# The low parts of all weight tiles move from GpSimd to VectorE

## The chip, the cores and the metric

The kernel runs on one core of one Trainium2 chip. The metric is device time in microseconds (us) for one execution, the median over runs. The engines are TensorE (PE; PEld are its weight loads), VectorE (DVE), ScalarE (ACT), GpSimd (POOL) and SyncE (SP, which issues most transfers). Each engine takes its own instructions in the order in which the program writes them, and engines wait for each other by semaphores.

## The reference

It is one inference step of a hybrid backbone with two layers, 640 tokens (512 latent, 128 context) of 1024 channels in float32. Cut to what matters here:

```python
for layer in range(DEPTH):                     # DEPTH = 2
    h = x * (1 + scale) + shift                # adaLN modulation from c / c_ctx
    u = h @ w_in                               # one combined input projection
    hy = hyena(u[hyena part])                  # two long convolutions, by FFT:
        # zf = rfft(z); cf = rfft(circ); y = irfft(zf * cf); z = gate * (y + z * skip)
    da = differential_attention(u[q, k, v])
    ml = latent_attention(u[q_lora, kv_lora, rope])
    for b, branch in enumerate((hy, da, ml)):
        branch = branch * silu(u[path b])
        merged += sigmoid(u[merge gate b]) * (branch @ w_branch[b])
    f = merged @ w_out
    x = layer_norm(ALPHA * x + g_ada * f)
```

The products with `w_in`, `w_branch` and `w_out` are matrix products at float32 precision.

## The kernel before

**Weights and their two parts.** The weights are cut into 98 tiles per layer of 128 output columns, 196 in all: 148 of 128x1024 (eight blocks of 128 input channels, `KD`) and 48 of 128x512 (the branch projections `mbranch`, four blocks, `CT`). TensorE multiplies in a reduced float32 format (fp32r), so a tile W is written as W = Wh + Wl: `Wh` is W rounded to that format, formed by ScalarE (`high_part`, its copies are recorded at L1129), and `Wl` is the difference W - Wh, formed by GpSimd (`low_part`; its subtraction `minus` is recorded at L1758). The activations are split in the same way (`Hh`/`Hl`, `BRh`/`BRl`, `MGh`/`MGl`).

**A tile on TensorE.** `project` multiplies a tile with the 640 tokens in two halves of 320. For each block it takes Wh with the high part of the activations (L769) and Wh with the low part (L770). Then it waits for the semaphore `w_lo` and takes the last third, Wl with the high part (L774). Wh and Wl have two buffers each (tile n uses n % 2), W has three (`NW`): SyncE's load of tile g waits for `w_lo` of tile g - 3 (L622).

**One list of steps.** For each layer there is one list `STEPS[l]`, and each engine walks it in order and does its own share of each step. A step is for example `conv 4` (an input tile of the Hyena branch), `zdft 4` (the last spectral step of a long convolution) or `inv 0` (an inverse transform). The table `UPTO` says at which place of the list the parts of the next tile are formed: at the step of tile n for tile n + 1 if the two are at most two steps apart, else at the step behind tile n. Before a low part its engine waits for ScalarE's high part of this tile (`w_hi`) and for TensorE to be through with tile n - 2 (`tile_done`).

**A layer's order.** Modulation and the transposed input (`ht`), with conv 0 and 1 among them (`two`); conv 2 and 3; the filters' spectra (`filt`, `fdft`); the first long convolution: `zt`, `zdft 0` to `zdft 4`, conv 4 to 7, `inv 0` to `inv 3`; then the second one, with `filt` steps and conv 8 to 11 ahead, `zdft 5` to `zdft 9`, path 0 to 3, `inv 4` to `inv 7`; queries, keys and values; differential attention, with gate and branch tiles (`mgate`, `mbranch`) between its steps; latent attention, likewise; the last paths, gates and branches; the output projection (`wo`) and the layer norm (`ln`).

In the list the relevant stretch of the first long convolution is: `... zdft 3, zdft 4, conv 4, conv 5, conv 6, conv 7, inv 0, inv 1 ...`. At `zdft 4` (and `zdft 9`) VectorE multiplies the spectra in one run of instructions: `product` (L1802 to L1807), two instructions for the mixed columns (L1539, L1540), and `product` again on 512 columns. The inverse transform (L960) waits for its end (`y_ready`, set at L1542). The short convolution on VectorE, ahead of and behind it, is L1496 to L1498.

**Other lines that come up.** L1393 is the row maximum of the softmax, L1400 to L1403 its weights for the differential attention, L1597 and L1598 multiply a branch tile by its gate and add it to the sum `MG`, L1486 forms `Hl` for odd blocks on VectorE, L1522 makes a filter, L1623 belongs to the rotary positions, L1750 is the normalisation at a layer's end.

Of the kernel before, what the change touches and what calls it, by code (L numbers as in the profile page):

```python
# [18 lines left out]
KD = D // 128  # L19
NT = NTOK // 128  # L20
HY, HY_FFN, POS = 512, 64, 33
CT = HY // 128
# [172 lines left out]
STEPS = [layer_steps(l) for l in range(DEPTH)]  # L195
# [5 lines left out]
def owned(kind, i):  # L201

    first = {"conv": T_HY, "path": T_PATH, "mgate": T_MERGE, "qk": T_Q, "v": T_V, "dqkv": T_DQ, "kr": T_KR}
    if kind in first:
        return [("in", first[kind] + i)]
    if kind == "mbranch":
        return [("br", i)]
    return [("out", i)] if kind == "wo" else []
# [4 lines left out]
TILE_AT = {}  # L213
for g_, (l_, kind_, i_, _) in enumerate(STREAM):
    TILE_AT.setdefault((l_, kind_, i_), g_)
NW = 3
NP = 5

SPLIT = [(kind, i) for kind, i in STEPS[0] if owned(kind, i)]
# [60 lines left out]
           w_hi=NSPLIT, w_lo=NSPLIT, up_ready=12, conv_ready=12, farg_ready=2, hid_ready=2, decay_ready=10,  # L280
# [27 lines left out]
def upto_table():  # L308


    table = {}
    for l in range(DEPTH):
        steps = [(n, step) for n, step in enumerate(STEPS[l]) if step[0] not in ("gmod", "nmod", "cload", "mload")]
        places = [n for n, (_, step) in enumerate(steps) if step in SPLIT_AT]
        table[l, STEPS[l].index(("ht" if l == 0 else "lam", 0))] = 2
        for n, (a, b) in list(enumerate(zip(places, places[1:])))[1:]:
            table[l, steps[a if b - a <= 2 else a + 1][0]] = n + 2
    return table


UPTO = upto_table()
# [55 lines left out]
def build(nc, A, O):  # L377

    f32, f32r = mybir.dt.float32, mybir.dt.float32r
    ALU = mybir.AluOpType  # L380
# [7 lines left out]
    with ctx:  # L388
        at = [(nc.sbuf_base + 31) // 32 * 32]

        def sb(name, shape, dtype=f32, over=None):

            if over is None:
                over = at[0]
                at[0] += -(-int(np.prod(shape[1:])) * 4 // 32) * 32
                assert at[0] <= nc.sbuf_usable_end, name
            return nc.alloc_sbuf_tensor_at(name, shape, dtype, offset=over)
# [7 lines left out]
        W = sb("W", [128, NW, KD, 128])  # L405
        Wh = sb("Wh", [128, 2, KD, 128], f32r)
        Wl = sb("Wl", [128, 2, KD, 128], f32r)
# [128 lines left out]
        sems = {}  # L536
# [34 lines left out]
        def after(name, l, count):  # L571

            return sems[name], l * PER[name] + count
# [6 lines left out]
        def filled(l, kind, i, j=0):  # L580

            s, u, _ = SLOT[l, kind, i, j]
            return full[s], u + 1
# [9 lines left out]
        def tile_done(l, n):  # L593

            l, n = (l, n) if n >= 0 else (l - 1, n + NSPLIT)
            return filled(l, "two", 0, n) if n < 2 else filled(l, *SPLIT[n])
# [17 lines left out]
        def _(sp):  # L614
            def weight(g):

                l, step, i, (kind, n) = STREAM[g]
                if g >= NW:
                    lb, sb_, ib, (kb, _) = STREAM[g - NW]
                    sp.wait_ge(*after("w_lo", lb, SPLIT_AT[sb_, ib] + 1))  # L620
                src = A[{"in": "w_in", "br": "w_branch", "out": "w_out"}[kind]][l, n]
                sp.dma_start(W[:, g % NW, 0:src.shape[1], :], src).then_inc(w_here[g % NW], 16)  # L622
# [750 lines left out]
        def _(dve):  # L1373
            def link(ins):

                chain["dve"] += 1
                ins.then_inc(dve_chain, 1)
                dve.wait_ge(dve_chain, chain["dve"])
# [3 lines left out]
            def own(name):  # L1382

                signalled[name] = signalled.get(name, 0) + 1
                return sems[name], signalled[name]

            TT, TS, STT = dve.tensor_tensor, dve.tensor_scalar, dve.scalar_tensor_tensor
# [8 lines left out]
            def da_weights(l, u):  # L1396
# [6 lines left out]
                STT(e[:, 0, 0:n], e[:, 1, 0:n], s[:, 6:7], e[:, 0, 0:n], ALU.mult, ALU.add).then_inc(sems["da_p"], 1)  # L1403
                dve.wait_ge(*own("da_p"))

            def ml_weights(l, u):

                n, s, e = keysn(u), st[:, u % (LAG + 1)], Em[u % (LAG + 1)]
                dve.wait_ge(*after("ml_exp", l, u + 1))
                link(dve.reciprocal(s[:, 4:5], s[:, 2:3]))  # L1410
                TS(e[:, 0:n], e[:, 0:n], s[:, 4:5], None, ALU.mult).then_inc(sems["ml_p"], 1)
                dve.wait_ge(*own("ml_p"))
# [12 lines left out]
                return dve.memset(raw[:, :, 643:644], 0.0)  # L1425

            for l in range(DEPTH):
                for kind, i in STEPS[l]:
                    if kind == "pmod":
                        dve.wait_ge(*filled(l, kind, i))  # L1430
                        ps = slot(l, kind, i)
# [4 lines left out]
                    elif kind in ("gmod", "nmod"):  # L1436
                        n = MODS[l].index((kind, i))
# [62 lines left out]
                    elif kind in ("ffn", "nffn"):  # L1500
                        dve.wait_ge(*filled(l, kind, i))
                        ps = slot(l, kind, i)
                        a, k = rr[:, 0], rr[:, 1]
# [20 lines left out]
                    elif kind in ("fdft", "zdft"):  # L1524
                        n = 10 * (i // 5) + 5 * (kind == "zdft") + i % 5
# [59 lines left out]
                    elif kind == "mbranch":  # L1585
                        n_, d = divmod(i, KD)
                        g = 12 * n_ + 4 + d
# [44 lines left out]
                    elif kind == "da_score":  # L1632
# [5 lines left out]
                        n = keysn(i)  # L1638
# [75 lines left out]
                    elif kind == "ml_score":  # L1714
# [3 lines left out]
                        if i:  # L1718
                            ml_weights(l, i - 1)
                    elif kind == "ml_ptrans" and i == MH * NT - 1:  # L1720
                        ml_weights(l, i)
                    elif kind == "xt":
                        dve.wait_ge(*filled(l, kind, i))
# [30 lines left out]
        @block.gpsimd  # L1754
        def _(pool):
            def minus(out, in_, high):

                return pool.tensor_tensor(out, in_, high.bitcast(f32), ALU.subtract)  # L1758

            def low_part(l, n):  # L1760
                g = TILE_AT[(l, *SPLIT[n])]
                pool.wait_ge(*after("w_hi", l, n + 1))
                if l or n >= 2:
                    pool.wait_ge(*tile_done(l, n - 2))
                k = CT if SPLIT[n][0] == "mbranch" else KD
                minus(Wl[:, n % 2, 0:k, :], W[:, g % NW, 0:k, :], Wh[:, n % 2, 0:k, :])\
                    .then_inc(sems["w_lo"], 1)

            for l in range(DEPTH):
                split = 0  # L1770
                for place, (kind, i) in enumerate(STEPS[l]):
                    while split < UPTO.get((l, place), 0):
                        low_part(l, split)
                        split += 1
                    if kind == "ht" and i % 2 == 0:
                        pool.wait_ge(*after("h_hi", l, i + 1))
                        minus(Hl[:, i, :], th[:, 0], Hh[:, i, :]).then_inc(sems["h_even"], 1)
                    elif (kind == "path" and i >= CT) or (kind == "inv" and i >= 4):
                        n_ = i if kind == "path" else i - 4
                        c = i % CT  # L1780
                        pool.wait_ge(*after("br_hi", l, n_ + 1))
                        minus(BRl[:, c, :], th[:, c % 2], BRh[:, c, :]).then_inc(sems["gate_used"], 1)
                    elif kind == "mbranch" and i >= 2 * KD:
                        d = i - 2 * KD
                        m = MG[:, NTOK * d:NTOK * d + NTOK]
                        pool.wait_ge(*after("mg_hi", l, d + 1))
                        minus(MGl[:, d, :], m, MGh[:, d, :]).then_inc(sems["mg_ready"], 1)
# [3 lines left out]
def keysn(u):  # L1791

    return LKEY if u % NT < 4 else CTX
# [86 lines left out]
```

## Time and profile before

| | |
|---|---|
| time, median of 2 runs | 2066.46 us (2062.74 to 2070.18) |
| the profiled execution's own time | 2072.13 us |
| its span, first to last instruction | 2070.0 us |
| mean granted TensorE clock | 0.972 of full speed |
| TensorE busy | 1915.8 us, 93% |
| VectorE busy | 1133.0 us, 55% |
| ScalarE busy | 639.9 us, 31% |
| GpSimd busy | 550.4 us, 27% |

Shares are of the span. A granted clock of 1.0 is 2.4 GHz, 0.5 is 1.2 GHz. Matmul ends are modelled, so a matmul's duration overlaps with its successor's; the pace is read from the starts. A group "line engine operation, out<-in" gives a count, the busy time, the mean duration of one in ns, and the idle time of its engine just before it with what ended most of that.

### The profile page before, as it was taken

To read this page: it belongs to the slowest core of one execution; us is meant where nothing else is said; L and a number is where in the kernel's file an instruction comes from. 1 tells how busy PE (TensorE), PEld (TensorE's weight loads), DVE (VectorE), ACT (ScalarE), POOL (GpSimd) and SP (SyncE) were. 2 spreads that over 40 slices of the span, in tenths; PEclk is the share of its full clock that TensorE was granted. 3 is DMA by queue.
4 is the path that set the end of the run, shared out by engine and by line. 5 is a ranking of instruction groups with operands and counts; after the bars stand their busy time and mean duration, and the time that the engine had idled before them with its cause. 6 is when DMAs were issued, how large, how long until landed. Compare 5 with 4: busy or idle time off the path is not lost.

```text
span 2070.0 us, 28060 instructions
## 1 busy us (share of the span) xinstructions
PE 1915.8 (93%) x11444; PEld 1639.8 (79%) x11444; DVE 1133.0 (55%) x1551; ACT 639.9 (31%) x1132; POOL 550.4 (27%) x248
## 2 busy tenths in 40 slices
PE   6799989999999999999968999899999999999995
PEld 4578679887786777899965787898788877789995
DVE  3558678345344343377776876744453434345644
ACT  2221321244323444422233222123442334442221
POOL 0221124222222111276221221331222301115551
PEclk9899999999999999999989999999999999999998
DMA  9011112111130111354620110221113101013531
GB/s 339 21 41 32 41 51 72 52 57 46 50 110 21 34 31 31 107 174 137 245 82 31 31 52 21 72 69 55 41 51 108 41 19 32 31 47 122 178 108 51
DMA packets 50159, 151.83 MB, mean 73 GB/s; under 512 B 11051, under 2 KB 12587, under 8 KB 48753
## 3 DMA queue, kind: packets, MB, share of 16 engines
q1 hardware_dynamic: 46432, 135.89, 19.5%
q10 hardware_dynamic: 3600, 14.16, 2.0%
q8 instruction: 91, 1.49, 0.3%
q14 instruction: 36, 0.29, 0.0%
HBM read 143.43 MB, written 6.59 MB: 72 GB/s over the span
## 4 chain that ended last, share of the span: by engine, by line
PE 75%; DVE 15%; ACT 5%; issue 3%; SPq 1%; DMA 1%; POOL 1%; ACTq 0%; DVEq 0%; POOLq 0%
PE PS L769 17%; PE PS L770 16%; PE PS L774 16%; PE PS L824 5%; PE PS L960 3%; PE PS L812 2%; PE PS L1078 2%; PE PS L859 2%; PE PS L862 2%; PE PS L1011 2%; PE PS L841 1%; ACT work L1129 1%; DVE MG L1598 1%; DVE work L1807 1%; ACT Wh L1129 1%
## 5 line engine op out<-in xcount | busy, mean ns | idle before, releaser
L1758 POOL TENSOR_TENSOR Wl<-W,Wh 128x1024 fp32r<-128x1024 f32 x196 | 456.5, 2331 | 1329.4 <-ACT Wh L1129 1284.2
L769 PE MATMUL PS<-Hh,Wh 128*128 128x320 f32 x2048 | 618.2, 316 | 20.0 <-ACT Wh L1129 9.4
L770 PE MATMUL PS<-Hl,Wh 128*128 128x320 f32 x2048 | 608.6, 312 | 0.0
L769 PEld LDWEIGHTS PS<-Hh,Wh 128*128 128x128 f32 x2048 | 389.7, 190 | 46.1 <-issue 28.1
L770 PEld LDWEIGHTS PS<-Hl,Wh 128*128 128x128 f32 x2048 | 389.6, 190 | 1.4 <-issue 1.2
L774 PE MATMUL PS<-Hh,Wl 128*128 128x320 f32 x2048 | 321.4, 309 | 0.9 <-POOL Wl L1758 0.9
L774 PEld LDWEIGHTS PS<-Hh,Wl 128*128 128x128 f32 x2048 | 305.6, 188 | 1.5 <-POOL Wl L1758 1.5
L1129 ACT ACTIVATE work<-PS 128x640 f32<-128x640 f32 (+10 forms) x322 | 180.8, 575 | 356.5 <-PE PS L824 95.5
L1393 DVE TENSOR_REDUCE st<-PS 128x1 f32<-128x640 f32 (+1 forms) x160 | 114.9, 718 | 284.1 <-PE PS L841 176.0
L1129 ACT ACTIVATE Wh<-W 128x1024 fp32r<-128x1024 f32 x196 | 185.0, 950 | 45.0 <-PE PS L774 18.1
L1241 ACT ACTIVATE th<-PS 128x640 f32<-128x640 f32 x64 | 45.1, 705 | 361.4 <-PE PS L774 361.4
L1129 ACT ACTIVATE raw<-PS 128x320 f32<-128x320 f32 (+4 forms) x98 | 38.1, 444 | 323.3 <-PE PS L774 275.3
L824 PE MATMUL PS<-work,MG 128*128 128x512 f32 x256 | 114.2, 603 | 12.7 <-ACT work L1129 6.6
L769 PE MATMUL PS<-BRh,Wh 128*128 128x320 f32 x384 | 116.3, 317 | 0.7 <-ACT Wh L1129 0.7
L770 PE MATMUL PS<-BRl,Wh 128*128 128x320 f32 x384 | 113.3, 309 | 0.0
L812 PE MATMUL PS<-ident,work 128*128 128x128 f32 (+2 forms) x592 | 87.5, 280 | 20.9 <-DVE work L1750 13.5
L824 PEld LDWEIGHTS PS<-work,MG 128*128 128x128 f32 x256 | 48.7, 193 | 72.6 <-issue 57.6
L812 PEld LDWEIGHTS PS<-ident,work 128*128 128x128 f32 (+2 forms) x592 | 73.3, 151 | 39.7 <-issue 21.4
L841 PE MATMUL PS<-work 96*128 96x320 f32 x256 | 81.0, 441 | 7.8 <-DVE MG L1598 4.5
L1444 DVE SCALAR_TENSOR_TENSOR raw<-work 128x1024 f32<-128x1024 f32 x46 | 82.9, 1802 | 7.4 <-DMA work<-in_w_mod_rows 5.9
L960 PE MATMUL PS<-MG,work 128*128 128x256 f32 x256 | 67.7, 425 | 17.8 <-DVEq L1542 17.8
L769 PE MATMUL PS<-MGh,Wh 128*128 128x320 f32 x256 | 76.5, 313 | 3.8 <-ACT Wh L1129 3.8
(193 smaller groups left out, 2585.5 us busy)
## 6 DMA issues: line engine op xcount, KB each, us to landing
W<-in_w_in SPq DMA_DIRECT2D x132, 512.0 KB, 3.5
W<-in_w_branch SPq DMA_DIRECT2D x48, 256.0 KB, 2.6
work<-in_w_mod_rows ACTq DMA_DIRECT2D x23, 512.0 KB, 4.0
pmod_w<-in_w_mod SPq DMA_DIRECT2D x8, 1024.0 KB, 17.0
W<-in_w_out SPq DMA_DIRECT2D x16, 512.0 KB, 5.5
late_modulation_w<-in_w_mod_rows SPq DMA_DIRECT2D x9, 512.0 KB, 7.8
work<-in_x_sample SPq DMA_DIRECT2D x2, 2048.0 KB
x_mid<-work SPq DMA_DIRECT2D x1, 2560.0 KB, 8.5
```

Of the source, the lines that this page charges most:

```text
L769: pe.matmul(out, Wh[:, b, kk, :], xh[:, kk, t], start=kk == 0, stop=False)
L770: pe.matmul(out, Wh[:, b, kk, :], xl[:, kk, t], start=False, stop=False)
L774: last = pe.matmul(out, Wl[:, b, kk, :], xh[:, kk, t], start=False, stop=kk == k - 1)
L812: return pe.transpose(out, in_, ident[0:p, 0:p])
L824: last = pe.matmul(ps[:, 512 * par:512 * par + HY], fwd[:, t, q, 128 * m:128 * m + 128], srcs[q][:, t, :], start=half == 0, stop=half == 1)
L841: last = pe.matmul(ps[:, 512 * a:512 * a + HALF], q_lat[:, 128 * t:128 * t + 128], k[:, HALF * a:HALF * a + HALF], start=True, stop=True)
L960: pe.matmul(ps[:, 256 * par:256 * par + 256], PM[:, par, q, 512 * m + 128 * c:512 * m + 128 * c + 128], inv[:, m, q, 256 * par:256 * par + ...
L1129: return act.activation(out, in_, ACT.Copy, scale=scale)
L1241: act.activation(halves(th[:, n % 2]), two(ps), ACT.Tanh, scale=0.5)\
L1393: return dve.tensor_reduce(out, two(ps) if n > CTX else ps[:, 0:n], mybir.AxisListType.XY if n > CTX else AX, ALU.max, negate=True)
L1444: ins = STT(mod_early if n < EARLY[l] else mod_late, modw[mod_buffer(l, n)], scale, cb[:, j], ALU.mult, ALU.mult, accum_out=modcs[:, at_ % ...
L1758: return pool.tensor_tensor(out, in_, high.bitcast(f32), ALU.subtract)
```

## The change

VectorE forms the low parts. At the top of each step of its own walk through the list, ahead of its own work for that step, it forms the parts that `UPTO` puts there, with the same waits and the same semaphore `w_lo`. GpSimd keeps its part of the activation differences (`Hl` of even blocks, `BRl`, `MGl`) and no longer counts places.

```diff
@@ VectorE @@
+            def low_part(l, n):
+
+                g = TILE_AT[(l, *SPLIT[n])]
+                dve.wait_ge(*after("w_hi", l, n + 1))
+                if l or n >= 2:
+                    dve.wait_ge(*tile_done(l, n - 2))
+                k = CT if SPLIT[n][0] == "mbranch" else KD
+                TT(Wl[:, n % 2, 0:k, :], W[:, g % NW, 0:k, :], Wh[:, n % 2, 0:k, :].bitcast(f32), ALU.subtract)\
+                    .then_inc(sems["w_lo"], 1)
+
...
             for l in range(DEPTH):
-                for kind, i in STEPS[l]:
+                split = 0
+                for place, (kind, i) in enumerate(STEPS[l]):
+                    while split < UPTO.get((l, place), 0):
+                        low_part(l, split)
+                        split += 1
@@ GpSimd @@
-            def low_part(l, n):
-                g = TILE_AT[(l, *SPLIT[n])]
-                pool.wait_ge(*after("w_hi", l, n + 1))
-                if l or n >= 2:
-                    pool.wait_ge(*tile_done(l, n - 2))
-                k = CT if SPLIT[n][0] == "mbranch" else KD
-                minus(Wl[:, n % 2, 0:k, :], W[:, g % NW, 0:k, :], Wh[:, n % 2, 0:k, :])\
-                    .then_inc(sems["w_lo"], 1)
-
             for l in range(DEPTH):
-                split = 0
-                for place, (kind, i) in enumerate(STEPS[l]):
-                    while split < UPTO.get((l, place), 0):
-                        low_part(l, split)
-                        split += 1
+                for kind, i in STEPS[l]:
```

## Rows read from the trace of the kernel before

**Rows 1.** Page, busy time, share of the span and instructions of each engine.
```profile
PE 1915.8 (93%) x11444; PEld 1639.8 (79%) x11444; DVE 1133.0 (55%) x1551; ACT 639.9 (31%) x1132; POOL 550.4 (27%) x248
```

**Rows 2.** Page, chain of work that ended last, by engine.
```profile
PE 75%; DVE 15%; ACT 5%; issue 3%; SPq 1%; DMA 1%; POOL 1%; ACTq 0%; DVEq 0%; POOLq 0%
```

**Rows 3.** Page, groups: count, busy us, mean ns, idle us before, what ended it.
```profile
L1758 POOL TENSOR_TENSOR Wl<-W,Wh 128x1024 fp32r<-128x1024 f32 x196 | 456.5, 2331 | 1329.4 <-ACT Wh L1129 1284.2
...
L774 PE MATMUL PS<-Hh,Wl 128*128 128x320 f32 x2048 | 321.4, 309 | 0.9 <-POOL Wl L1758 0.9
...
L960 PE MATMUL PS<-MG,work 128*128 128x256 f32 x256 | 67.7, 425 | 17.8 <-DVEq L1542 17.8
```

**Rows 4.** Timeline of VectorE, first product: start us, duration us.
```profile
146.22 1.23 DVE L1802 TENSOR_TENSOR work<-work 128x1024 f32<-128x1024 f32 x1 [1.22 <-ACT work L1129]
147.37 3.44 DVE L1803 TENSOR_TENSOR work<-work 128x1024 f32<-128x1024 f32 x1
...
154.49 3.32 DVE L1807 TENSOR_TENSOR work<-work 128x1024 f32<-128x1024 f32 x1
...
175.29 0.69 DVE L1807 TENSOR_TENSOR work<-work 128x512 f32<-128x512 f32 x1
```

**Rows 5.** Timeline of GpSimd, the same stretch: start us, duration us.
```profile
147.14 2.58 POOL L1758 TENSOR_TENSOR Wl<-W,Wh 128x1024 fp32r<-128x1024 f32 x1 [23.70 <-ACT Wh L1129]
153.58 3.14 POOL L1758 TENSOR_TENSOR Wl<-W,Wh 128x1024 fp32r<-128x1024 f32 x1 [3.86 <-ACT Wh L1129]
160.63 3.12 POOL L1758 TENSOR_TENSOR Wl<-W,Wh 128x1024 fp32r<-128x1024 f32 x1 [3.90 <-ACT Wh L1129]
```

**Rows 6.** Timeline of TensorE, the same stretch and the inverse behind it.
```profile
156.22 2.51 PE L774 MATMUL PS<-Hh,Wl 128*128 128x320 f32 x16
...
176.19 6.67 PE L960 MATMUL PS<-MG,work 128*128 128x256 f32 x16 [3.37 <-DVEq L1542]
...
183.14 3.62 PE L960 MATMUL PS<-MG,work 128*128 128x256 f32 x16
187.04 3.62 PE L960 MATMUL PS<-MG,work 128*128 128x256 f32 x16
```

**Rows 7.** Groups of VectorE, each shape apart: busy us, mean ns, idle us before.
```profile
L1598 DVE TENSOR_TENSOR MG<-MG,th 128x640 f32<-128x640 f32 x32 | 47.2, 1474 | 1.1
...
L1623 DVE TENSOR_TENSOR work<-work 128x512 f32<-128x512 f32 x16 | 11.1, 692 | 0.5
...
L1807 DVE TENSOR_TENSOR work<-work 128x512 f32<-128x512 f32 x4 | 7.1, 1766 | 0.1
...
L1486 DVE TENSOR_TENSOR Hl<-th,Hh 128x640 fp32r<-128x640 f32 x8 | 6.6, 826 | 2.0 <-ACT Hh L1129 1.7
```

**Rows 8.** Timeline of VectorE, last instruction of the second product.
```profile
294.89 2.84 DVE L1807 TENSOR_TENSOR work<-work 128x512 f32<-128x512 f32 x1
```

**Rows 9.** Timeline of TensorE, second product.
```profile
275.84 2.51 PE L774 MATMUL PS<-Hh,Wl 128*128 128x320 f32 x16
...
297.94 5.54 PE L960 MATMUL PS<-MG,work 128*128 128x256 f32 x16 [5.51 <-DVEq L1542]
```

**Rows 10.** Windows: length, busy us of PE, PEld, DVE, ACT, POOL; granted clock; DMA.
```profile
297.90:303.90 6.00, 5.96 (x21) 5.07 (x22) 0.00 (x0) 0.00 (x0) 0.00 (x0) 0.68 0.74 262
...
1046.90:1060.40 13.50, 0.04 (x1) 0.07 (x2) 12.71 (x21) 3.75 (x5) 5.09 (x2) 0.59 0.00 0
1060.40:1069.70 9.30, 8.49 (x36) 8.05 (x37) 6.80 (x16) 3.15 (x5) 3.10 (x2) 0.50 0.94 355
```

**Rows 11.** Waits of TensorE: total us, times, longest us.
```profile
PE PS L769 <- DVE work L1522: 5.1, 1, 5.1
...
PE PS L841 <- DVE MG L1598: 4.5, 12, 0.5
```

**Rows 12.** Timeline of TensorE, end of the first layer's differential attention.
```profile
551.28 0.33 PE L812 MATMUL PS<-ident,work 128*128 128x128 f32 x1 [0.99 <-DVE work L1403]
```

**Rows 13.** Timeline of VectorE, normalisation at the end of the first layer.
```profile
1052.19 8.03 DVE L1750 TENSOR_SCALAR work<-work,lnmv,lnr 128x1024 f32<-128x1024 f32 x5
```

## The prediction

> **What bounds the kernel now.** I read the busy line first, then the chain of work that ended last, then the groups by line, and only then the timeline of the stretches where a low part is needed. The busy line says who has room: TensorE is busy 93% of the span, VectorE 55%, GpSimd 27% [rows 1]. The chain says who sets the end: TensorE holds 75% of it, VectorE 15%, GpSimd 1% [rows 2]. So a slower VectorE costs nothing on the average and something in the stretches where TensorE waits for it. The groups say how the low parts stand: GpSimd takes 2331 ns for one, 456.5 us for 196, and sits idle before them for ScalarE's high part; TensorE, whose last third of each tile (L774) needs them, has waited 0.9 us for them in the whole run [rows 3]. There is thus almost no wait for low parts to remove. The third row of that group is what matters most: TensorE waits 17.8 us, four times, ahead of the inverse transforms (L960), for VectorE's spectral product.
>
> Those four places are the stretches to read. In the first one VectorE multiplies the spectra in one unbroken run from 146.22 to 175.98 [rows 4]. In it GpSimd forms three low parts [rows 5], those of tiles conv 5, 6 and 7, which TensorE multiplies meanwhile: conv 5's last third starts at 156.22, and after conv 7 TensorE waits 3.37 us for the product and starts the inverse at 176.19 [rows 6].
>
> **Work moved.** 148 low parts of 128x1024 and 48 of 128x512 go from GpSimd to VectorE. VectorE's subtraction of two SBUF operands takes 1.23 us at 1024 [rows 4] and 0.69 at 512; the same kind of operation, a float minus its rounded part, took 0.83 at 640 [rows 7], which lies between. So VectorE gets 148 x 1.23 + 48 x 0.69 = 215 us more, from 1133 to about 1348 us before anything is subtracted, 65% of the span: no bound by itself. The DMA queues get no instruction from it; SyncE's loads wait for the low part three tiles back as before, and those that wait for a late one are two tiles ahead of need.
>
> **Locks removed.** A VectorE instruction with two SBUF inputs does not run beside a GpSimd subtraction: L1803 at 147.37 takes 3.44 us instead of 1.23, and ends as GpSimd's 147.14 instruction ends at 149.72; it happens twice more in the run, to L1807 at 154.49 and once behind it, 3.32 each (one of the two stands in [rows 4, 5]). The product of the first stretch loses 2.2 + 2.1 + 2.1 = 6.4 us so. The Trainium skill states this as an exclusive lock on the port pair that the two engines share, held for the whole instruction ("SBUF — State Buffer", section "SBUF: two separate sides"); by that rule alone the product would end 6.4 us earlier and the wait of 3.37 would vanish, which is the first rival below. The trace agrees on the lock.
>
> **The new wait, which decides.** All engines walk one list of steps, and the low part of conv 5 has its place at step conv 4. In the list the step with the product (zdft 4) is ahead of conv 4. GpSimd has nothing to do at zdft 4 and forms the part as soon as ScalarE has the high part, at 147.14. VectorE comes to that place only when the product is through: 175.98 - 6.4 = 169.58, and one part takes it to about 170.85. TensorE needs it at 156.22 and is in order, so it stands still 14.6 us, with conv 6, conv 7 and the inverse queued behind. Conv 6 and 7 then follow at their pace (7.04 us a tile), their low parts in time; the product has long been ready, so the old wait of 3.37 is gone: 14.6 - 3.4 = +11.2 us. In the second stretch (the other filter order, where path 1 stands for conv 5) there is a fourth lock: L1807 at 512 takes 2.84 instead of 0.69, twice in four in its group [rows 7, 8]. The product ends at 297.73 - 8.55 = 289.18, the part at 290.43, needed at 275.84: 14.6 us, less the old wait of 5.51 [rows 9]: +9.1. Layer 1 repeats both (the four old waits sum to the 17.8 of [rows 3]). Sum: 2 x 11.2 + 2 x 9.1 = +40.6 us.
>
> **The clock.** After the old wait TensorE's granted clock is at its lower level: the first inverse block takes 6.95 us, the next 3.90 [rows 6], a loss of 3.0; in the second stretch 0.68 over 6.0 us, a loss of 1.9 [rows 10]. These go, and a like loss comes after the longer idle time. It is not shown for 14.6 us ahead of projections. Bounds: 1.9 as in the second stretch, and 4.65, half of the 9.3 us at 0.50 that follow the 13.5 us pause at the end of layer 0 [rows 10]. I take 3.0, by the dense work behind the first stretch's wait, since dense work follows here too. Net 0 twice and +1.1 twice: +2.2. The four stretches give +42.8, from 38.4 to 49.4.
>
> **The rest of the list.** Elsewhere VectorE has slack and the parts are small against a tile. Four places are not free. In each attention's second half, L1598 runs 1.47 us in the mean for 0.83 unlocked [rows 7]; without the lock but with a part of 1.23 behind it, the next softmax maximum starts about 0.6 later, less the wait of up to 0.5 that TensorE had for it [rows 11]: 16 times +0.4, +6. At the end of the differential attention a part stands ahead of the last weights, for which TensorE already waits 0.99 [rows 12]: +1.2 twice, +2.5. At the start of layer 1 five normalising instructions take 8.03 us, two of them locked [rows 13]: -4.2 for the locks, +2.5 for two parts that now stand in the same order, and part of the 5.1 wait for L1522 behind it [rows 11]: -3. Score stages, gates and merges are single waits of 0.2 to 0.7 us of either sign, near zero as a sum. Together +5, bounds -2 and +12.
>
> **Sum.** 42.8 + 5 = +47.8 us on the profiled execution, whose 2072.13 us (span 2070.0 and 2.1 around it) is 0.3% above the median 2066.46; scaled to the median, +47.7: 2114 us, 2.3% slower. Bounds +36 to +61: 2102 to 2128.
>
> **Rivals.**
> Lock relief (not slower): the place is the same step, the price is what the lock costs there. If conv 5's part were in time, the product would end 6.4 or 8.55 us earlier, the waits of 17.8 and their slow clock (2 x 3.0 + 2 x 1.9 = 9.8) would go, and with +5 for the rest the time would be 2066 - 27.6 + 5 = 2044. It decides if VectorE reaches the place before 156.22 - 1.23 = 155.0, thus if the part stood ahead of the product's eighth instruction; the written order is against it. The Trainium skill's "GPSIMD Engine Reference", section "4.1 Engine selection", wants elementwise work on VectorE, GpSimd being about two times slower for two inputs; the rows agree on the ratio (2331 against some 1100 ns in the mean).
>
> Partly given back: the four stops come, the clock costs only 1.9 after each, and VectorE's freed locks shorten the waits of [rows 11] and their like by some 8 us, where the rest was taken at +5: 38.4 - 8 = +30, 2096 us. For it: such waits exist. Against it: each is short, and parts now stand in the same queue.
>
> Attention turns VectorE-bound: the 0.6 us behind each L1598 is paid in full, and again by the exponentials and the transposes behind it, 32 x 0.8 = 25 instead of 6, on top: 2066 + 67 = 2133. Against it: VectorE idles between the maxima for TensorE's scores.
>
> That the parts do not move is excluded: the only place that counted them up is the new one.
>
> **Chances.** Forecast 0.70, partly given back 0.17, lock relief 0.05, attention-bound 0.08. The range takes in the second and leaves out most of the last two: 2095 to 2128. About 2% is what a measurement of this kernel can tell from no change; that line is at 2108. Slower: 0.59 of the forecast's 0.70 and 0.08, 0.67. Within: 0.11 of the forecast, 0.17 and 0.03 of the lock relief, 0.31. Faster: 0.02, if the relief reached every VectorE stretch of the chain.
>
> **What would show it.** Four idle times of about 14.6 us ahead of L774, put down to VectorE's low part, at tiles conv 5 and path 1; none ahead of L960; L1803 at 1.23 us in all of its executions; VectorE's busy time under 1348 us by what the locks held. The prediction is wrong if TensorE starts conv 5's last third before the product ends, if the granted clock stays low for longer than 10 us after the stops, or if the softmax stages add waits of whole microseconds.

## The result and the profile after

The changed kernel takes 2125.64 us (median of 2 runs, 2125.34 to 2125.94), against 2066.46: ratio 1.0271, 95% interval 1.0245 to 1.0298, so 2.7% slower. Forecast were 2114 and a range of 2095 to 2128. The profiled execution has a span of 2123.6 us, 53.6 above that of before. (Single runs of the kernel before lie near 2062 or near 2070, but for one of 3184 at a granted clock of 0.555, which is left out; later ones, beside the experiments, had medians of 2069 to 2071, and each ratio below is to those of its own chip.)

The page, busy line and three groups, answering to [rows 1, 3]:

```profile
PE 1925.1 (91%) x11444; PEld 1645.7 (77%) x11444; DVE 1191.9 (56%) x1747; ACT 638.5 (30%) x1132; POOL 103.5 (5%) x52
...
L1413 DVE TENSOR_TENSOR Wl<-W,Wh 128x1024 fp32r<-128x1024 f32 x196 | 215.2, 1101 | 336.6 <-ACT Wh L1129 315.8
...
L774 PE MATMUL PS<-Hh,Wl 128*128 128x320 f32 x2048 | 328.7, 314 | 58.7 <-DVE Wl L1413 58.7
```

VectorE got 215.2 us of low parts and yet only 59 us more busy time (1133.0 to 1191.9). The difference, 156 us, was time held by GpSimd's subtractions: compared one by one, VectorE's 1551 other instructions are 149 us shorter in sum after the change, and nearly all of it falls in those that ran beside a low part of GpSimd's before. TensorE's wait for low parts rose from 0.9 to 58.7 us. Where it falls is in the timeline of TensorE, and it answers to [rows 6] in the first product stretch and to [rows 9] in the second:

```profile
173.16 4.64 PE L774 MATMUL PS<-Hh,Wl 128*128 128x320 f32 x16 [14.67 <-DVE Wl L1413]
182.74 2.51 PE L774 MATMUL PS<-Hh,Wl 128*128 128x320 f32 x16
189.78 2.51 PE L774 MATMUL PS<-Hh,Wl 128*128 128x320 f32 x16
192.13 3.61 PE L960 MATMUL PS<-MG,work 128*128 128x256 f32 x16
...
303.36 4.64 PE L774 MATMUL PS<-Hh,Wl 128*128 128x320 f32 x16 [14.67 <-DVE Wl L1413]
...
1206.32 4.01 PE L774 MATMUL PS<-Hh,Wl 128*128 128x320 f32 x16 [14.68 <-DVE Wl L1413]
1335.47 4.26 PE L774 MATMUL PS<-Hh,Wl 128*128 128x320 f32 x16 [14.68 <-DVE Wl L1413]
```

There are four stops of 14.7 us, and none ahead of L960. VectorE's timeline in the first of them, answering to [rows 4], shows why:

```profile
148.32 1.23 DVE L1803 TENSOR_TENSOR work<-work 128x1024 f32<-128x1024 f32 x1 [1.22 <-ACT work L1129]
149.46 1.22 DVE L1804 TENSOR_TENSOR work<-work 128x1024 f32<-128x1024 f32 x1
...
170.97 0.69 DVE L1808 TENSOR_TENSOR work<-work 128x512 f32<-128x512 f32 x1
171.87 1.23 DVE L1413 TENSOR_TENSOR Wl<-W,Wh 128x1024 fp32r<-128x1024 f32 x1 [0.21 <-DVE work L1808]
173.02 0.61 DVE L1510 TENSOR_SCALAR MG<-raw,vecs 128x642 f32<-128x642 f32 x1
```

The product runs unlocked now (L1804, formerly L1803, takes 1.22 where it took 3.44) and lasts 23.3 us instead of 29.8; the low part of conv 5 stands right behind it.

Starts of the same tile on TensorE in both traces give the account, stage by stage (difference of starts at the end of a stage less that at its beginning): the four product stretches +10.8, +9.6, +9.9, +9.0 = +39.2; the two latent attentions +10.8 and +5.3 = +16.1 (from the windows below); the start of layer 1 -2.9; the remainder, +1.2, is the ends of the differential attention (+5.4 in all), the merges of the last branch (-3.9), +2.1 at the kernel's start, ahead of the first stretch, and about -2.4 elsewhere.

The last weights of the differential attention and the normalisation, answering to [rows 12] and [rows 13]:

```profile
574.29 0.33 PE L812 MATMUL PS<-ident,work 128*128 128x128 f32 x1 [2.12 <-DVE work L1403]
```

```profile
1086.59 4.21 DVE L1764 TENSOR_SCALAR work<-work,lnmv,lnr 128x1024 f32<-128x1024 f32 x5
```

The first wait is 1.13 longer for the low part ahead of it; the five normalising instructions are 3.8 shorter without the locks.

### The profile page after: what moved, and what is told of

Its sections match the earlier page's. It is cut to its first block, busy times and chain, and to the rows that moved or that the text cites. A ratio compares the mean times of both kernels' runs of the same rounds, so it can differ in the third digit from the quotient of the medians.

```text
span 2123.6 us, 27956 instructions
## 1 busy us (share of the span) xinstructions
PE 1925.1 (91%) x11444; PEld 1645.7 (77%) x11444; DVE 1191.9 (56%) x1747; ACT 638.5 (30%) x1132; POOL 103.5 (5%) x52
## 4 chain that ended last, share of the span: by engine, by line
PE 77%; DVE 13%; ACT 4%; issue 3%; SPq 1%; DMA 1%; POOL 0%; DVEq 0%; ACTq 0%
PE PS L774 18%; PE PS L769 17%; PE PS L770 17%; PE PS L824 5%; PE PS L960 3%; PE PS L859 2%; PE PS L812 2%; PE PS L1078 2%; PE PS L862 2%; PE PS L841 1%; ACT work L1129 1%; PE PS L1011 1%; PE PS L1067 1%; DVE Wl L1413 1%; PE PS L800 1%
## 5 line engine op out<-in xcount | busy, mean ns | idle before, releaser
L769 PE MATMUL PS<-Hh,Wh 128*128 128x320 f32 x2048 | 616.2, 315 | 11.1 <-DVE work L1678 3.9
L769 PEld LDWEIGHTS PS<-Hh,Wh 128*128 128x128 f32 x2048 | 388.6, 190 | 36.1 <-issue 27.8
L1413 DVE TENSOR_TENSOR Wl<-W,Wh 128x1024 fp32r<-128x1024 f32 x196 | 215.2, 1101 | 336.6 <-ACT Wh L1129 315.8
L774 PE MATMUL PS<-Hh,Wl 128*128 128x320 f32 x2048 | 328.7, 314 | 58.7 <-DVE Wl L1413 58.7
L774 PEld LDWEIGHTS PS<-Hh,Wl 128*128 128x128 f32 x2048 | 312.3, 192 | 59.7 <-DVE Wl L1413 59.7
L1772 POOL TENSOR_TENSOR BRl<-th,BRh 128x640 fp32r<-128x640 f32 x24 | 50.1, 2086 | 1631.8 <-DVE BRh L1597 1130.1
L769 PE MATMUL PS<-BRh,Wh 128*128 128x320 f32 x384 | 116.1, 316 | 0.7 <-ACT Wh L1129 0.7
L841 PE MATMUL PS<-work 96*128 96x320 f32 x256 | 79.8, 436 | 3.2 <-ACT work L1129 2.2
L769 PE MATMUL PS<-MGh,Wh 128*128 128x320 f32 x256 | 76.6, 313 | 3.8 <-ACT Wh L1129 3.8
L1458 DVE SCALAR_TENSOR_TENSOR raw<-work 128x1024 f32<-128x1024 f32 x46 | 74.7, 1624 | 5.0 <-DMA work<-in_w_mod_rows 3.5
```

What stands on the lines that cost most here:

```text
L769: pe.matmul(out, Wh[:, b, kk, :], xh[:, kk, t], start=kk == 0, stop=False)
L774: last = pe.matmul(out, Wl[:, b, kk, :], xh[:, kk, t], start=False, stop=kk == k - 1)
L841: last = pe.matmul(ps[:, 512 * a:512 * a + HALF], q_lat[:, 128 * t:128 * t + 128], k[:, HALF * a:HALF * a + HALF], start=True, stop=True)
L1413: TT(Wl[:, n % 2, 0:k, :], W[:, g % NW, 0:k, :], Wh[:, n % 2, 0:k, :].bitcast(f32), ALU.subtract)\
L1458: ins = STT(mod_early if n < EARLY[l] else mod_late, modw[mod_buffer(l, n)], scale, cb[:, j], ALU.mult, ALU.mult, accum_out=modcs[:, at_ % ...
```

## The experiments

Two theories were set against each other. *Order*: time is lost where a low part stands, in VectorE's own order, behind work that TensorE needs later, or ahead of work that it needs sooner. *Load*: VectorE is short of time as a whole, 59 us over 196 parts, 0.3 us each wherever they stand.

| kernel | time, us | ratio to before, 95% interval |
|---|---|---|
| after | 2125.64 | 1.0271 (1.0245 to 1.0298) |
| e1_in_product | 2059.17 | 0.9963 (0.9946 to 0.9980) |
| e2_six_back | 2080.67 | 1.0058 (1.0037 to 1.0078) |
| e3_six_alone | 2104.45 | 1.0178 (1.0153 to 1.0204) |
| e4_latent_later | 2116.76 | 1.0238 (1.0212 to 1.0264) |
| e7_latent_own | 2101.29 | 1.0152 (1.0131 to 1.0173) |
| e6_all_places | 2024.30 | 0.9780 (0.9754 to 0.9807) |
| e8_formed_twice | 2083.99 | 1.0073 (1.0044 to 1.0102) |

**e1_in_product.** Only the order on VectorE changes.

```diff
                             for s in range(2):
                                 product(dve, link, TT, ALU, PM[:, s], HS[:, s], tB, tC)
+                                for _ in range(2 - s):
+                                    low_part(l, split)
+                                    split += 1
```

> All 196 low parts stay on VectorE; six per layer move in its order from behind the spectral product into it: those of conv 5 and 6 (path 1 and 2) behind the first six instructions of the product, that of conv 7 (path 3) behind the next six. Order theory (the time is lost where the low part stands behind work that TensorE needs later): the part of conv 5 is ready at about 154.7 on the time scale of before and needed at 156.2, so the four stops of 14.6 us ahead of L774 go; the product ends at 169.6 + 3 x 1.23 = 173.3 where TensorE arrives at 172.8, so the waits ahead of L960 are about 0.5 each instead of 17.8 in all, and the first inverse blocks run at the upper clock. After less 39 for the stops and less some 26 more: about 2060 us. Load theory (VectorE is short of time as a whole, 59 us over 196 parts, 0.3 each wherever they stand): the work is the same, so within 5 us of 2125.

Measured: 2059.17. The same 196 instructions on the same engine (VectorE 1191.1 us busy against 1191.9) are worth 66 us by twelve changes of place. VectorE's and TensorE's timelines in the first stretch:

```profile
149.99 1.23 DVE L1811 TENSOR_TENSOR work<-work 128x1024 f32<-128x1024 f32 x1
151.25 2.36 DVE L1413 TENSOR_TENSOR Wl<-W,Wh 128x1024 fp32r<-128x1024 f32 x2
...
160.82 1.23 DVE L1413 TENSOR_TENSOR Wl<-W,Wh 128x1024 fp32r<-128x1024 f32 x1
```

```profile
153.94 2.51 PE L774 MATMUL PS<-Hh,Wl 128*128 128x320 f32 x16
160.98 2.51 PE L774 MATMUL PS<-Hh,Wl 128*128 128x320 f32 x16
168.02 2.51 PE L774 MATMUL PS<-Hh,Wl 128*128 128x320 f32 x16
170.89 3.69 PE L960 MATMUL PS<-MG,work 128*128 128x256 f32 x16 [0.36 <-DVEq L1559]
174.86 3.62 PE L960 MATMUL PS<-MG,work 128*128 128x256 f32 x16
```

Two parts are through at 153.6, ahead of the need at 153.94. The wait ahead of L960 is 0.36 instead of 3.37, and the first inverse block takes 3.97 (170.89 to 174.86) instead of 6.95 [rows 6]. Load is refuted as a general price.

**e2_six_back and e3_six_alone.** VectorE passes over the six parts per layer of conv 5 to 7 and path 1 to 3, and GpSimd forms them (e2), or the reverse (e3). In both kernels each part also waits for the one ahead of it, since two engines form them.

```diff
+LATE = [n for n, (kind, i) in enumerate(SPLIT) if (kind == "conv" and 5 <= i <= 7) or (kind == "path" and 1 <= i <= 3)]
...
                     while split < UPTO.get((l, place), 0):
-                        low_part(l, split)
+                        if split not in LATE:
+                            low_part(l, split)
                         split += 1
```

> Only the six low parts per layer of conv 5 to 7 and path 1 to 3 go back to GpSimd, 184 stay on VectorE. Order theory: the four stops go, the locks in the product and the waits ahead of L960 come back as before the change (17.8 in all): 39 us less than after, about 2086. Load theory: 12 x 0.3 = 4 us less, about 2122.

> The opposite part alone: only these six per layer are formed by VectorE at the changed places, the other 184 by GpSimd as before. Order theory: the four stops of 14.6 us come, the locks within the product go, net +39: about 2105. Load theory: 12 x 0.3 = 4 us more, about 2070.

Measured: 2080.67 and 2104.45, both near Order's numbers (2086 and 2105). TensorE's waits (total, times, longest), first in e3, where twelve parts alone bring the four stops, then in e2, where the stops are gone and the product's wait is back:

```profile
PE PS L776 <- DVE Wl L1417: 58.8, 4, 14.7
```

```profile
PE PS L962 <- DVEq L1561: 13.4, 4, 3.4
```

Of the difference of e2 and e1, 21.5 us, the four product stretches hold 18.2 by the starts of the same tiles: this is what GpSimd's twelve parts cost by holding the product, 13.4 - 1.4 = 12.0 us of waits (four of 0.36 remain in e1), and slower first inverse blocks, in three of the four, for the other 6. Another 3.8 lie ahead of the first stretch, where the two kernels do the same: that start came between 2.3 us earlier and 2.9 later than before's in the eight traces. In e2 the product's second instruction is locked again, 2.33 us in the mean of eight:

```profile
L1825 DVE TENSOR_TENSOR work<-work 128x1024 f32<-128x1024 f32 x8 | 18.6, 2328 | 0.0
```

The wait is 3.4 in all four where it was 5.5 in two of them [rows 9]: the fourth lock of the second stretch came from the part of qk 0, which GpSimd formed from 294.84 on, as the last instruction of the product began [rows 8]; it stays on VectorE in e2.

**e4_latent_later and e7_latent_own.** Even without the stops, the prediction's rest of +5 was too small, most of it in the latent attention. The timeline of VectorE after the change, and of TensorE beside it:

```profile
709.13 0.82 DVE L1612 TENSOR_TENSOR MG<-MG,th 128x640 f32<-128x640 f32 x1
709.99 1.23 DVE L1413 TENSOR_TENSOR Wl<-W,Wh 128x1024 fp32r<-128x1024 f32 x1
711.14 0.82 DVE L1393 TENSOR_REDUCE st<-PS 128x1 f32<-128x640 f32 x1
711.99 0.16 DVE L1420 RECIPROCAL st<-st 128x1 f32<-128x1 f32 x1
712.19 0.29 DVE L1421 TENSOR_SCALAR work<-work,st 128x128 f32<-128x128 f32 x1
```

```profile
712.53 0.33 PE L812 MATMUL PS<-ident,work 128*128 128x128 f32 x1 [1.09 <-DVE work L1421]
```

The part (a gate tile's, not needed for a while) stands between the merge and the next softmax, whose weights TensorE waits for. In both kernels the parts move behind score steps; in e4 all of them behind the next one, where there is one, in e7 those of gate tiles to the tile's own step, three score steps on. This is the edit of e7:

```diff
+DVE_AT = {}
+for (l_, p_), count_ in UPTO.items():
+    kind_, u_ = STEPS[l_][p_]
+    own_ = STEPS[l_].index(SPLIT[count_ - 1])
+    if kind_ == "ml_ptrans":
+        if SPLIT[count_ - 1][0] != "mbranch":
+            p_ = own_
+        else:
+            p_ = STEPS[l_].index(("ml_score", u_ + LAG + 1)) + 1
+    DVE_AT[l_, p_] = count_
...
-                    while split < UPTO.get((l, place), 0):
+                    while split < DVE_AT.get((l, place), 0):
```

> As after, but in the latent attention a low part stands behind the next score step's maximum and weights instead of ahead of them (8 + 8 parts per layer move by one to three steps). Order theory: the waits of 1.09 us of L812 for L1421, 12 of them, go, and with them the short stretches at the lower clock; the waits for L1598 stay away; about 14 to 20 us less than after, 2106 to 2112. Load theory: no change, 2125.

> As after, with the latent attention's parts alone moved as in e6_all_places, and the product left as it is. Order theory: the four stops of 14.6 us stay, the waits of L812 for L1421 and of L859 for ScalarE go, with the short stretches at the lower clock: 16 to 22 us less than after, 2104 to 2110. If the lower clock there comes from something else than these waits, only the direct 12 x 1.05 us go: 2113. Load theory: 2125.

Measured: 2116.76, short of what was expected, and 2101.29, more than was expected. The waits of TensorE say why e4 fell short. First after the change, where the row holds ten of the twelve new waits of 1.09 and two of 2.4 that were 2.1 before (the other two new ones stand under `raw`); then e4, then e7:

```profile
PE PS L812 <- DVE work L1421: 15.7, 12, 2.4
```

```profile
PE PS L866 <- ACT work L1136: 11.4, 10, 1.3
```

```profile
PE PS L870 <- ACT work L1140: 4.1, 10, 0.7
```

In e4 the wait was only handed on: the part now delays the second softmax maximum, ScalarE's exponential behind it, and a copy that ScalarE has queued behind that, for which TensorE waits 1.33 us eight times where it waited 0.3 before. In e7 the part stands where VectorE waits for scores anyway. The windows of both latent attentions show time and clock (length; busy us of PE, PEld, DVE, ACT, POOL; granted clock; DMA share; GB/s), before, after and in e7:

```profile
641.40:862.20 220.80, 209.26 (x1200) 163.06 (x1198) 87.29 (x163) 96.82 (x203) 33.03 (x18) 0.99 0.11 34
1646.70:1869.20 222.50, 211.00 (x1200) 163.63 (x1198) 87.26 (x163) 96.80 (x203) 33.02 (x18) 0.98 0.11 34
```

```profile
666.70:898.30 231.60, 216.12 (x1201) 166.86 (x1199) 97.06 (x180) 95.75 (x204) 2.57 (x1) 0.96 0.11 32
1697.50:1925.30 227.80, 212.32 (x1200) 164.86 (x1197) 97.06 (x180) 95.44 (x203) 2.57 (x1) 0.97 0.11 33
```

```profile
664.70:882.50 217.80, 209.23 (x1200) 163.44 (x1198) 97.34 (x180) 97.43 (x203) 2.57 (x1) 0.98 0.10 33
1685.00:1901.60 216.60, 207.67 (x1201) 162.93 (x1199) 97.35 (x180) 97.43 (x204) 2.57 (x1) 0.99 0.11 33
```

The change made the two stages 10.8 and 5.3 us longer; placed well, the same parts make them 3.0 and 5.9 shorter than before. TensorE's granted clock is 0.96 and 0.97 after the change and 0.98 and 0.99 in e7. In windows cut where the clock changes its level, the time short of the full rate, (1 - clock) x length, sums to 16.3 us over the two stages after the change, to 5.1 before and to 5.1 in e7. So about 11 of the 16 us lost there went with the clock. Four of the twelve waits of 1.09 us have a stretch at 0.50 within 3 us behind them, eight have none. The first one, behind the wait that ends at 793.96:

```profile
673.60:796.40 122.80, 115.88 (x629) 87.98 (x629) 52.67 (x99) 52.83 (x110) 0.00 (x0) 1.00 0.09 28
796.40:799.80 3.40, 3.40 (x19) 1.94 (x15) 1.01 (x3) 0.89 (x2) 0.00 (x0) 0.50 0.00 0
```

Waits and clock went together, and with the new waits gone (e7) the clock was back; why it fell behind some of them and not behind others is not shown.

**e6_all_places.** e1's and e7's edits together, and the parts of `dqkv 0` and `dqkv 3` at their own steps.

> All 196 parts on VectorE, those of the Hyena stretch inside the product as in e1_in_product; in the latent attention the part of a gate tile stands at that tile's own step (behind three score steps instead of ahead of the first), that of a branch tile behind the next score step; the parts of dqkv 0 and dqkv 3 at their own steps. Order theory: against e1_in_product (2059) the latent attention, which there costs about 16 us over before, falls to below before (12 times 0.4 to 0.7 us of lock less), some 18 us, and the end of the differential attention gives 2 x (1.1 + 1.3) back: 2036 to 2045 us. Load theory: the work is the same, 2059.

Measured: 2024.30, below the expected 2036 to 2045, and 2.2% faster than before (interval 1.9 to 2.5%). Of the 35.1 us between the spans of e1 and e6, the starts of the same tiles give 25.2 to the latent attentions (18 were expected) and 7.3 to the ends of the differential attention (4.8 expected), where TensorE's wait for the last weights is back at 2.0 us for both layers:

```profile
PE PS L825 <- DVE work L1416: 2.0, 2, 1.0
```

The rest, some 2.6, is spread over score steps and merges.

**e8_formed_twice.** Load again, by doubling it.

```diff
+                if SPLIT[n] not in IN_PRODUCT:
+                    link(once())
+                once().then_inc(sems["w_lo"], 1)
```

> As e6_all_places, but each of the 184 low parts outside the Hyena product is formed twice in succession on VectorE, the second after the first (about 136 x 1.25 + 48 x 0.7 = 204 us more VectorE work; the result is the same). Load theory: 204 us more of the same work costs as much as the 215 us of the change would, about 0.3 us each, some 55 us: 2079. Order theory: most of it stands where VectorE waits for TensorE anyway; paid are only the places on the path: the start of layer 1 (2 x 1.2), the score stages of the differential attention (0.2 each) and the latent attention's edges, 5 to 20 us: 2029 to 2044.

Measured: 2083.99, 59.7 above e6. This is near Load's number (2079), and Order's 2029 to 2044 missed. VectorE is busy 1398.3 us, 67% of the span. Where it was paid is in windows of layer 0 over the same work: the differential attention (13 parts), the latent attention (17) and the stretch from the last paths to the layer's end (28). First e6, then e8:

```profile
391.00:501.80 110.80, 102.69 (x645) 85.31 (x644) 68.56 (x118) 46.52 (x97) 0.00 (x0) 1.00 0.17 50
626.80:844.50 217.70, 209.12 (x1199) 163.31 (x1197) 97.36 (x180) 97.44 (x203) 2.58 (x1) 0.98 0.10 33
844.50:1037.20 192.70, 178.43 (x1202) 174.81 (x1201) 155.45 (x205) 49.44 (x74) 30.35 (x12) 0.98 0.48 169
```

```profile
396.70:517.40 120.70, 108.44 (x643) 89.98 (x643) 81.24 (x131) 46.52 (x97) 0.00 (x0) 0.94 0.15 46
643.00:862.50 219.50, 210.67 (x1200) 163.40 (x1197) 116.69 (x199) 97.34 (x203) 2.58 (x1) 0.98 0.10 32
862.50:1067.40 204.90, 179.53 (x1202) 174.83 (x1201) 183.42 (x232) 49.63 (x74) 30.24 (x12) 0.98 0.47 160
```

The second copies cost 9.9 us, 1.8 us and 12.2 us: 0.76, 0.11 and 0.44 us a part. So Load has the sum right and the places wrong, since it wants the same price wherever a part stands. Nor is VectorE's idle time free, which Order's expectation took for granted. In the differential attention the first copy cost 0.2 us at a score step, the second 1.4: the room there is that of one part. These waits make some 4 of the 9.9 us; most of the rest went with the clock, 0.94 against 1.00. In the last stretch VectorE was busy 155 of 193 us with one copy and 183 of 205 with two. TensorE's waits in e8 show both places: ahead of the score steps of the differential attention 2.9 us each, where e6 has 1.5, and for low parts, ten of the twelve in the last stretches of the two layers:

```profile
PE PS L1025 <- ACT work L1280: 17.2, 6, 2.9
...
PE PS L788 <- DVE Wl L1428: 14.8, 12, 2.0
```

## Why the prediction was right, and where it was not

**The bound and the view.** Right. The four waits ahead of L960 were the places that decided, and the average occupancy of VectorE (56%) told nothing of them.

**Work moved.** 215 us forecast, 215.2 measured.

**Locks.** Right but for one reading: L1803 of [rows 4] did not end as GpSimd's instruction ended at 149.72 but at 150.81, so it did its own work behind it. All eight executions of each 1024-wide instruction of the product take 1.22 to 1.23 us, and GpSimd's parts in e2 bring the 2.33 back. The Trainium skill's exclusive lock ("SBUF — State Buffer", section "SBUF: two separate sides") is what these rows show.

**The new wait.** Right in place, number and size: 14.6 forecast, 14.67 to 14.68 measured, at conv 5 and path 1 of both layers. e3 shows that these parts alone do it, and e1 that it is the place in VectorE's order and not the engine.

**The clock behind the stops.** Taken at 3.0 us of loss each, bounds 1.9 and 4.65. The windows from the stop's end to the inverse have a granted clock of 0.86, 0.87, 0.89 and 0.88 over 19 us, a loss of 2.1 to 2.7; the inverse itself starts at the full rate:

```profile
173.10:192.10 19.00, 18.95 (x112) 18.95 (x113) 9.54 (x11) 2.61 (x7) 0.00 (x0) 0.86 0.24 84
303.30:322.10 18.80, 18.75 (x112) 18.75 (x113) 2.36 (x2) 3.55 (x5) 0.00 (x0) 0.87 0.34 113
1205.30:1224.20 18.90, 17.88 (x112) 17.88 (x113) 10.50 (x12) 2.61 (x7) 0.00 (x0) 0.89 0.25 85
1334.60:1353.60 19.00, 18.13 (x112) 18.14 (x113) 3.17 (x3) 3.54 (x5) 0.00 (x0) 0.88 0.35 111
```

The stretches gave +39.2 for +42.8: most of the 3.6 is this term (12.0 taken, about 9.5 measured).

**The rest of the list.** The step that missed. The term "16 times +0.4, +6" for the latent attention measured +16.1, beyond the bound of +12 set for the whole rest. Its direct part came near the forecast: by the starts of the matmuls, each of the twelve new waits of 1.09 for the softmax weights costs 1.05, and 0.5 to 0.8 of it comes back just ahead, at L841, where TensorE no longer waits for L1598 [rows 11]: +4.9 in all. What the term left out is the clock, 16.3 us short of the full rate where it was 5.1, so +11.2. The condition set ahead, that the prediction fails if the softmax stages add waits of whole microseconds, was met: twelve new waits of 1.09 us. The third rival, 25 us for the attention, lay as near to 16 as the forecast did, but by its own mechanism, the delay paid in full and again behind it, it did not come: the direct part is +4.9. The start of layer 1 came as forecast (-2.9 for -3). The end of the differential attention was forecast at +2.5 and gave +5.4; by the starts, 2.3 of it is the wait that was forecast and 2.6 comes with waits for L1678 (3.9 us in all after the change), which were not foreseen.

**The sum.** +47.7 forecast, +59.2 measured on the medians, +53.6 on the spans: within the range. Against the spans, 10 us more came from the latent attention and 4 less from the stretches. The rest as a whole came to +14.4, outside its own bounds of -2 and +12; that the stretches came out lower and took part of this off the sum is luck. That the medians differ by more lies in the runs of before, of which the profiled one was slower than the median.

**The rivals.** Lock relief was no forecast for this change, but its mechanism is real: with the parts inside the product (e1) the time is 2059 and with all places mended (e6) 2024, below the 2044 that the rival gave. The second rival's shorter waits came too ([rows 11]: 5.1 became 3.0 at L769, and the 4.5 at L841 went), 6.6 us, but the new waits and the clock of the latent attention outweighed them. The rule of the Trainium skill that wants elementwise work on VectorE ("GPSIMD Engine Reference", section "4.1 Engine selection") holds here only with the place: the same 196 instructions on VectorE make the kernel 2.7% slower or 2.2% faster.

## What to carry to other kernels

When a step moves to another engine "at the same place in the order", ask what that engine has in front of it there: an engine with nothing to do runs ahead of the list, a busy one does not, and the consumer waits for the whole run of work in between. Look for places by the deadline, behind the work that is needed sooner and ahead of the work that is needed later, before judging the engine. An idle share does not say how much more work fits: here room was for one part at a score step and not for two.

## What the runs showed of the hardware that was not expected

GpSimd's subtractions held VectorE for some 150 us of its 1133 busy us (149 instruction by instruction, 1133.0 + 215.2 - 1191.9 = 156 by the busy times), so that taking 215 us of work over raised its busy time by 59 only. And with waits of about 1 us, repeated through a stage of 220 us, TensorE's granted clock came down from 0.99 to 0.96 (first latent attention); with those waits gone, in e7, it was 0.98.
